# Odd layer by halves of heads: delta core, row stages and output product reordered, gate factor without a quotient

### What does this kernel compute?

```python
def odd_layer(x, ...):
    proj = rmsnorm_2(x, norm_g) @ w_in                       # 2048 -> 6160 columns
    xc, zc, qd, kd, vd, zd, a_pre, b_pre = split_cols(proj, OD_SIZES)
    yc = rg_lru(dwconv(xc) + conv_c_b, ...) * silu(zc)
    q, k, v = split(silu(dwconv([qd, kd, vd])), 3)           # 8 heads of 128
    q, k = l2norm(q), l2norm(k)
    od = gated_delta_chunkwise(q, k, v, sigmoid(b_pre), g)   # chunks of 64, a triangular inverse per chunk and head
    yd = rmsnorm_2(od, onorm_g) * silu(zd)
    return concatenate([yc, yd]) @ w_out                     # added to x: the output

def rg_lru(xconv, gate_w, gate_b, lam):
    a = exp(log_a)
    inp = sqrt(-expm1(2 * log_a)) * (i * xconv)              # the gate factor is under this root
    ...
```

### What does the change do?

The weight columns of od_d are reordered: decay and beta columns first, then q, k, v of heads 0 to 3, the rest of the gates, then q, k, v of heads 4 to 7. Row stages, unit norms and the delta core are done by half, each half's core among the weight tiles of the products. The row stages go round four buffers in place of three. Squares for the norms are one or two large GpSimd multiplications and a VectorE sum in place of ScalarE squares of single heads. The output product is in three parts (chunks 0 to 7, 8 to 11, 12 to 15), and its sum with x lies in space of xA_lo, which is idle by then; the staging and the HBM round trip of y are gone. The gate factor is (1 + decay squared) times x instead of 2x / (1 + x). The pace goes from 1.4 to 1.5.

```diff
-OD_PACE = 1.4
+OD_PACE = 1.5
...
-        g = even_split(4112)
-        self.plan("od_d", "od_w_in_2", range(DC), 2048, [g[-1], *g[:-1]])
+        z = [(3072 + c0, w) for c0, w in even_split(1040)]
+        rows = [(1024 * part + 512 * q, 512) for q in range(2) for part in range(3)]
+        self.plan("od_d", "od_w_in_2", range(DC), 2048, [z[-1], *rows[:3], *z[:-1], *rows[3:]])
         self.plan("od_out_a", "od_w_out_2", range(8), 0, even_split(D))
-        self.plan("od_out_b", "od_w_out_2", range(8, 16), 0, even_split(D))
+        self.plan("od_out_b", "od_w_out_2", range(8, 12), 0, even_split(D))
+        self.plan("od_out_c", "od_w_out_2", range(12, 16), 0, even_split(D))
...
             yield from self.rg_lru()
-            yield from self.delta_rows()
+            yield from self.delta_rates()
+            yield from self.delta_rows(0)
+            yield from self.delta_core(0)
+            yield from self.delta_gates()
+            self.add("delta_norm", h=0)
+            yield from self.delta_rows(1)
+            self.add("delta_gain")
+            yield from self.delta_out(0)
+            yield from self.delta_core(1)
+            self.add("delta_norm", h=4)
+            for _ in range(4):
+                yield
+            yield from self.delta_out(4)
...
             yield from self.product("od_d", "A", range(DC), "evac")
+            self.add("x_back")
+            yield from self.product("od_out_a", "B", range(8), "evac_sum")
+            yield from self.product("od_out_b", "B", range(8, 12), "evac_sum")
...
         interleave(products(), side(), OD_PACE)
-        self.add("stage_load", g=0)
-        self.add("stage_load", g=1)
...
-        fill(core(), self.product("od_out_a", "B", range(8), "evac_stage"))
-        for g in range(4):
-            self.add("y_load", g=g, used=(self.uses[0], self.uses[1]))
-        run(self.product("od_out_b", "B", range(8, 16), "evac_out"))
+        run(self.product("od_out_c", "B", range(12, 16), "evac_out"))
...
     def rg_ratio(n):
-        x, tm = k.view(OD_C + 6144, 8, T)[:, n, :], k.spare[:, :]
+
+        decay, x = (k.view(OD_C + at, 8, T)[:, n, :] for at in (4096, 6144))
         wait.wait_ge(s["rg_powers"], n + 1)
-        dve.tensor_scalar(tm, x, 1.0, None, ALU.add).then_inc(*chain.inc())
-        wait.wait_ge(*chain.done())
-        dve.reciprocal(tm, tm).then_inc(*chain.inc())
-        wait.wait_ge(*chain.done())
-        dve.scalar_tensor_tensor(x, x, 2.0, tm, ALU.mult, ALU.mult).then_inc(s["rg_ratios"], 1)
+        dve.tensor_tensor(k.spare[:, :], decay, decay, ALU.mult).then_inc(*chain.inc())
+        wait.wait_ge(*chain.done())
+        dve.scalar_tensor_tensor(x, k.spare[:, :], 1.0, x, ALU.add, ALU.mult).then_inc(s["rg_ratios"], 1)
...
-    def delta_squares(tt):
...
-        for h in range(16):
-            a.wait_ge(s["delta_squared"], 16 * tt + h)
-            act.activation(junk, x[:, tt, h * P:(h + 1) * P], ACT.Square,
-                           accum_out=st[:, tt, h:h + 1]).then_inc(s["delta_squared"], 1)
...
+    def delta_squares(q):
...
+        for tt in range(TT):
+            t = pool.tensor_tensor(to[:, tt], qk[:, tt], qk[:, tt], ALU.mult)
+        t.then_inc(s["delta_squared"], 1)
+
+    def delta_norm(h):
+        rows = k.view(OD_Q, TT, 3072)[:, :, 2048 + h * P:2560 + h * P]
+        wait.wait_ge(k.bank_read[0], order.at["core_last", h // 4] + 1)
+        pool.tensor_tensor(k.idle("B", 1, slice(12, 16), TT, 512), rows, rows, ALU.mult).then_inc(s["norm_squared"], 1)
...
+    def x_back():
         wait.wait_ge(s["x_stored"], 32)
...
+        wait.wait_ge(s["tile_used"], order.last_tile["od_d"] + 1)
+        for g in range(4):
+            cols = slice(g * 512, (g + 1) * 512)
+            pool.dma_start(k.sums()[:, :, cols], between()[:, :, cols]).then_inc(k.x_returned[g], 16)
```

More of the change, by code:

```diff
@@ L794, in rg_lru, with delta_rates, delta_rows @@
         yield
-    def delta_rows(self):
+    def delta_rates(self):
+        while self.landed("od_d", 4096, 4112) is None:
+            yield
+        self.add("delta_decay", u=self.use(3))
+        for _ in range(6):
+            yield
+        self.add("delta_cols", u=self.use(3))
+        yield
+    def delta_rows(self, q):
+        first = 12 * q
+        tiles = {first + 4 * part + i: 8 * part + 4 * q + i for part in range(3) for i in range(4)}
+        kept = []
         def turn(n):
             u = self.at["delta_turn", n] = self.use(n % 2)
-            self.add("delta_turn", n=n, u=u)
+            self.add("delta_turn", n=n, c=tiles[n], u=u)
         def conv(n):
-            self.add("delta_conv", n=n, u=self.at["delta_turn", n])
+            self.add("delta_conv", n=n, c=tiles[n], u=self.at["delta_turn", n])
         def squash(n):
@@ L812, in keep, with units, delta_gates @@
         def keep(n):
-            self.add("delta_keep", n=n, u=self.at["delta_back", n])
-        while self.landed("od_d", 4096, 4112) is None:
+            self.add("delta_keep", n=n, c=tiles[n], u=self.at["delta_back", n])
+            kept.append(n)
+        def units():
+            self.add("delta_squares", q=q)
             yield
-        self.add("delta_decay", u=self.use(3))
-        for _ in range(6):
             yield
[L820 to L826, removed]
+            self.add("delta_rstd", q=q)
+            yield
             for tt in range(TT):
-                self.add("delta_squares", tt=tt)
+                for h in (4 * q, 8 + 4 * q):
+                    self.add("delta_unit", tt=tt, h=h)
                 yield
[L830 to L834, removed]
+        unit = units()
+        for _ in staggered(range(first, first + 12), [turn, conv, squash, None, None, None, back, keep],
+                           until=lambda n: self.landed("od_d", tiles[n] * P, (tiles[n] + 1) * P)):
+            if first + 7 in kept:
+                next(unit, None)
             yield
+        yield from unit
+    def delta_gates(self):
         for tt in range(TT):
@@ L838, in delta_rows, with delta_core @@
             yield
[L840 to L848, removed]
-            for tt in range(TT):
-                u = self.at["decay", tt] = (self.use(2 * tt), self.use(2 * tt + 1))
-                self.add("core_decay", q=q, tt=tt, u=u)
+    def delta_core(self, q):
+        for i in range(4):
+            b = 2 * (i % 2)
+            self.add("core_turn", q=q, i=i, b=b, u=(self.use(b), self.use(b + 1)))
+        self.at["core_turn", q] = tuple(self.uses)
+        yield
+        for tt in range(TT):
+            u = self.at["decay", tt] = (self.use(2 * tt), self.use(2 * tt + 1))
+            self.add("core_decay", q=q, tt=tt, u=u)
+        yield
+        for tt in range(TT):
+            u = self.at["keys", tt] = (self.use(2 * tt), self.use(2 * tt + 1))
+            self.at["core_keys", q, tt] = u[0]
+            self.add("core_keys", q=q, tt=tt, u=u, u_decay=self.at["decay", tt])
+        yield
+        for lv in (1, 2):
+            for tt in range(TT):
+                self.add("core_mask", q=q, lv=lv, tt=tt)
+        for tt in range(TT):
+            self.add("core_first", q=q, tt=tt, u=self.use(2 * tt))
+        for tt in range(TT):
+            self.add("core_scores", q=q, tt=tt, u=self.at["keys", tt][1], u_decay=self.at["decay", tt][1])
+        yield
+        grown = [self.uses[2 * tt + 1] for tt in range(TT)]
+        for lv in range(1, N_LEVELS - 1):
+            for tt in range(TT):
+                u = self.at["core_join", q, lv, tt] = self.use(2 * tt)
+                self.add("core_join", q=q, lv=lv, tt=tt, u=u)
+                if lv + 2 < N_LEVELS - 1:
+                    self.add("core_mask", q=q, lv=lv + 2, tt=tt)
+            if lv == N_LEVELS - 3:
+                self.add("core_operands", q=q)
@@ L852, in delta_core @@
             yield
             for tt in range(TT):
[L854 to L862, removed]
@@ L863, in delta_core @@
-            for tt in range(TT):
-                self.add("core_scores", q=q, tt=tt, u=self.at["keys", tt][1], u_decay=self.at["decay", tt][1])
-            yield
[L866 to L880, removed]
@@ L881, in delta_core @@
-            for tt in range(TT):
-                self.add("core_bridge", q=q, tt=tt, u=self.use(2 * tt))
-            yield
[L884 to L911, removed]
+                u = (self.use(2 * tt), self.use(2 * tt + 1))
@@ new lines, in delta_core @@
+                self.add("core_grow", q=q, lv=lv, tt=tt, u=u, grown=grown[tt])
+                grown[tt] = self.uses[2 * tt + 1]
+            yield
+        for tt in range(TT):
+            self.add("core_bridge", q=q, tt=tt, u=self.use(2 * tt))
+        yield
+        for tt in range(TT):
+            self.add("core_corner", q=q, tt=tt, u=self.use(2 * tt), grown=grown[tt])
+        yield
+        self.at["core_inverse", q] = self.uses[2]
+        u = (self.use(0), self.use(1))
+        self.add("core_values", q=q, u=u)
@@ new lines, in delta_core, with delta_out @@
+        yield
```

(169 more changed lines are left out.)

4 lines of the change are left out of this document (removed).

### What does the profiler show before the change?

How to read it: one execution, slowest core, us unless ns; L and a number is a source line. 1 busy time by engine, 2 the same in 40 slices (tenths; PEclk the granted TensorE clock), 3 DMA queues, 4 the chain that set the end, 5 groups by cost and what they waited for, 6 DMA issues and landing times.

```text
span 2300.7 us, 28970 instructions
## 1 busy us (share of the span) xinstructions
PE 2182.0 (95%) x11637; PEld 1853.6 (81%) x11637; DVE 1275.3 (55%) x1827; ACT 1107.1 (48%) x1780; POOL 159.0 (7%) x154
## 2 busy tenths in 40 slices
PE   8999989989999999999998999999999998988889
PEld 6789877768888888888887888879977887877777
DVE  5454455465545555555556444655456567766545
ACT  6443444555444444444445445544445555675333
POOL 1001020010000000000001000000002000000331
PEclk9999999989999999999999999999999999999999
DMA  6645444445565565565655665644645644544125
GB/s 226 196 140 157 148 146 150 153 162 185 185 191 192 185 190 192 186 190 192 202 194 180 194 194 180 204 134 141 216 148 185 221 149 133 170 140 150 66 81 195
DMA packets 202470, 393.53 MB, mean 171 GB/s; under 512 B 12753, under 2 KB 51929, under 8 KB 200928
## 3 DMA queue, kind: packets, MB, share of 16 engines
q1 hardware_dynamic: 195072, 361.73, 49.0%
q0 software_dynamic: 7264, 29.95, 3.8%
HBM read 383.17 MB, written 8.45 MB: 170 GB/s over the span
## 4 chain that ended last, share of the span: by engine, by line
PE 86%; DVE 6%; ACT 4%; issue 2%; DMA 1%; POOL 1%; SPq 0%; DVEq 0%; ACTq 0%; POOLq 0%
PE gemm L1126 26%; PE gemm L1128 25%; PE gemm L1127 25%; PE bank L1109 4%; DVE w_lo L2042 2%; ACT w_hi L1639 1%; PE bank L1201 1%; ACT arena L1678 1%; ACT arena L1938 1%; PE bank L1516 0%; DVE spare L2478 0%; PE bank L1506 0%; PE bank L1228 0%; PE bank L1227 0%; DVE arena L2049 0%
## 5 line engine op out<-in xcount | busy, mean ns | idle before, releaser
L2042 DVE TENSOR_TENSOR w_lo<-w_raw,w_hi 128x1024 fp32r<-128x1024 f32 (+5 forms) x712 | 870.0, 1226 | 731.4 <-ACT w_hi L1639 730.0
L1639 ACT ACTIVATE w_hi<-w_raw 128x1024 fp32r<-128x1024 f32 (+5 forms) x712 | 726.7, 1025 | 654.6 <-PE gemm L1128 615.4
L1126 PE MATMUL gemm<-w_hi,xA_hi 128*128 128x512 f32 (+6 forms) x1952 | 763.5, 391 | 12.6 <-DVE w_lo L2042 12.6
L1128 PE MATMUL gemm<-w_hi,xA_lo 128*128 128x512 f32 (+6 forms) x1952 | 745.7, 382 | 0.0
L1127 PE MATMUL gemm<-w_lo,xA_hi 128*128 128x512 f32 (+6 forms) x1952 | 745.4, 382 | 0.0
L1126 PEld LDWEIGHTS gemm<-w_hi,xA_hi 128*128 128x128 f32 x1952 | 372.5, 191 | 73.0 <-DVE w_lo L2042 14.9
L1128 PEld LDWEIGHTS gemm<-w_hi,xA_lo 128*128 128x128 f32 x1952 | 371.3, 190 | 60.4
L1127 PEld LDWEIGHTS gemm<-w_lo,xA_hi 128*128 128x128 f32 x1952 | 372.8, 191 | 56.0
L1126 PE MATMUL gemm<-w_hi,xB_hi 128*128 128x512 f32 x896 | 357.0, 398 | 0.0
L1128 PE MATMUL gemm<-w_hi,xB_lo 128*128 128x512 f32 x896 | 351.3, 392 | 0.0
L1127 PE MATMUL gemm<-w_lo,xB_hi 128*128 128x512 f32 x896 | 350.8, 391 | 0.0
(11 more groups left out here) (336 smaller groups left out, 1252.2 us busy)
## 6 DMA issues: line engine op xcount, KB each, us to landing
w_raw<-in_w_up SPq DMA_DIRECT2D x128, 512.0 KB, 3.7
w_raw<-in_w_down SPq DMA_DIRECT2D x128, 512.0 KB, 3.6
w_raw<-in_ev_w_in SPq DMA_DIRECT2D x112, 512.0 KB, 3.4
w_raw<-in_w_in SPq DMA_DIRECT2D x64, 512.0 KB, 3.8
w_raw<-in_od_w_in SPq DMA_DIRECT2D x64, 458.0 KB, 3.7
w_raw<-in_w_out SPq DMA_DIRECT2D x32, 512.0 KB, 3.4
w_raw<-in_ev_w_out SPq DMA_DIRECT2D x32, 512.0 KB, 4.3
w_raw<-in_od_w_in SPq DMA_DIRECT2D x32, 512.0 KB, 4.0
```

The source lines that it names most:

```text
L1126: pe.matmul(out, xh, hi, start=(k0 + j == 0), stop=False)
L1128: t = pe.matmul(out, xl, hi, start=False, stop=(k0 + j == nk - 1))
L1639: act.activation(k.w_hi[:, j % SPLIT_SLOTS, 0:GRAN * w], piece, ACT.Copy).then_inc(s["w_hi_made"], 1)
L2042: dve.tensor_tensor(k.w_lo[:, slot, cols], k.raw[:, j % RAW_SLOTS, cols], k.w_hi[:, slot, cols].bitcast(F32), ALU.subtract).then_inc(s["w_ ...
```

### How long did it take before?

| | |
|---|---|
| time, median of 3 runs | 2303.07 us (2302.78 to 2304.16) |
| profiled execution | time 2301.96 us, span 2300.7 us |
| TensorE (PE) busy | 2182.0 us, 95% of the span |
| VectorE (DVE) busy | 1275.3 us, 55% |
| ScalarE (ACT) busy | 1107.1 us, 48% |
| GpSimd (POOL) busy | 159.0 us, 7% |
| mean granted TensorE clock | 0.978 of full speed |
| TensorE's share of the chain that ended last | 86% |

### Faster or slower?

Run time went up by 1.7%.

The changed kernel takes 2341.59 us (2340.91 to 2344.5), against 2302.93 us beside it: a ratio of 1.0171, 95% interval 1.0154 to 1.0189. It is 39 us slower; the prediction was 2274 us.

The account below looks back on a forecast made before the run. It took TensorE to bound the odd layer. Returns of 6 to 8, 8 plus 5, and about 10 us were summed to about 33 us; less 4 us for the end, 29 us, giving 2274 us, range 2254 to 2295 us.

Parts of the forecast that it names:

- the opening one: Odd layer: TensorE bounds it, so gains come only where it idles or is clocked down; some 47 us at stake.
- the sum of 33 us: Odd layer: expected returns from the reciprocal, squares and norms, core waits and store of y, about 33 us together.
- The gate factor, put at 6 to 8 us: Recurrent stage: removing a 1.75 us reciprocal per each of eight tiles from VectorE's queue should return 6 to 8 us.
- The row stages, squares and clock: From 2050 to 2120 us: spreading norms, squares on GpSimd, returns about 8 us idle plus 5 us clock loss.
- The cores' waits and the store of y: Both cores and the store of y: weight tiles at every step instead of a few return about 10 us.
- The bare end: New end: second core's norm and output splits have few tiles beside them; 4 us taken off the gain.
- way to the other side: Second core runs past od_out_b, bare before the last eight tiles, some 40 us: about 2312 us; slower given 0.07.

### Why was the prediction wrong?

**The main cause of the measured time: moving x by an odd number of 128-byte steps against w, which made each 512-column product matmul take 233.1 ns instead of 227.2 ns, in the whole kernel.** The change allocates the stationary operand x behind the arena, so that its distance from the moving operand w, 40960 bytes before (a multiple of 256), becomes 123520 (128 past one). With the changed kernel's x put back in its old place and everything else as changed, the kernel took 2307.05 us instead of 2341.59; with x left at the end but 128 bytes further on, 2305.64 us. The kernel before with x alone moved to the end took 2337.01 us instead of 2303.23, and with nothing but 128 bytes of padding in front of x, 2334.94 us; with the same padding in front of all its tensors, w and x together, it took 2298.65 us (2305.86 us without, beside it). In the same 400 us at full clock the five kernels with w and x a multiple of 256 bytes apart pass 1727 to 1732 product matmuls, the three others 1682. The size fits once the clock is taken out. Ahead of the odd layer there are 496 weight tiles of 512 columns with 12 matmuls each; some 5600 of these 5952 matmuls follow one another without a gap at full clock, and 5600 x 5.5 ns (the mean of that whole stretch, 227.4 against 232.9 ns) are 31 us. The odd layer of the changed kernel starts 34.5 us later, but 3.4 us of this are lowered clock, of which each execution has its own amount: this one has 61.4 us at half clock ahead of the odd layer, the one of the kernel before 54.6 us. In the two old kernels in which only the place of x was moved it starts 30.8 and 29.7 us later. With half of the time at half clock taken off, it starts at 1754 to 1755 us in all those five kernels and at 1785 to 1786 us in the three others.

**The step that failed first** was the opening one: that the change can act only in the odd layer, where TensorE stands idle or has a lowered clock, because its matmuls are the same in number and nearly in width. Their number was the same (8544 on the gemm tiles in both); their price was taken for granted. The diff's few lines on the placing of x were read as bookkeeping. No wait and no clock would have shown the cost, only the distance between the starts of two matmuls, or their count in a stretch.

By the Trainium skill (TensorE: Matmul & The Clock Gate, section Step-by-step: what each phase is for), TensorE reads its two operands through independent SBUF ports, and loading weights does not steal read bandwidth from the running matmul. From that alone one would not expect the place of x against w to matter. The runs here differ: 1682 matmuls against 1727 to 1732 at equal clock, by a padding of 128 bytes, and the measurement decides. Why the chip does this is not shown, and offsets other than 0 and 128 were not tried at 512 columns.

**The second failure is the sum of 33 us for the odd layer.** With x placed as before, the kernel's ratio to before is 1.0019 (1.0007 to 1.0032): the change with all its other parts is 4 us slower, not 29 us faster. The odd layer itself took 520.5 us with x put back and 523.2 us with x at the end but 128 bytes further on, against 518.9 us before and 518.7 us before with all tensors 128 bytes further on: 2 to 4 us longer. The terms of the sum were 6 to 8, 8 + 5 and 10 us, which is 29 to 31 us and not 33. One by one:

- The gate factor, put at 6 to 8 us, is the one term that held: alone in the kernel before it gives 2293.55 us against 2305.86, ratio 0.9948 (0.9931 to 0.9964), and the odd layer is 6.5 us shorter in the profile. So the rest of the reordering costs time: 8 to 11 us in the odd layer by the profiles (520.5 us with x put back and 523.2 us with x at the end and 128 bytes on, 512.4 us with the gate factor alone). By the medians it is some 16 us (3.8 us above the kernel before, 12.3 us below it), but these hold lowered clock from ahead of the odd layer too.
- The row stages, squares and clock, put at 13 us, gave nothing that shows. TensorE's idle time in the odd layer (length less busy) was 518.9 - 471.1 = 48 us before, 512.4 - 469.4 = 43 us with the gate factor alone and 520.5 - 471.6 = 49 us with x put back and all the rest changed. These are its stages in the kernel with x put back (od_c, od_d, od_out_a, od_out_b, od_out_c; busy us with counts for the five engines, then granted clock, DMA share and GB/s):

```profile
1788.70:1883.80 95.10, 93.11 (x424) 76.83 (x423) 49.90 (x67) 52.59 (x73) 1.76 (x3) 1.00 0.63 196
1883.80:2152.80 269.00, 242.52 (x1687) 209.48 (x1685) 183.88 (x296) 141.61 (x246) 31.45 (x31) 0.95 0.45 130
2152.80:2232.00 79.20, 71.31 (x637) 59.70 (x635) 54.01 (x88) 34.46 (x66) 23.88 (x27) 0.96 0.44 139
2232.00:2280.80 48.80, 41.10 (x396) 34.52 (x393) 27.36 (x43) 14.81 (x24) 8.50 (x6) 0.93 0.28 87
2280.80:2309.20 28.40, 23.58 (x96) 19.11 (x96) 10.65 (x14) 3.90 (x4) 2.89 (x4) 0.92 0.20 74
```

  and these the stages of the gate factor alone (od_c, od_d, core with od_out_a, od_out_b):

```profile
1785.60:1880.80 95.20, 93.21 (x426) 76.91 (x424) 50.80 (x67) 53.18 (x72) 1.76 (x3) 1.00 0.63 202
1880.80:2108.90 228.10, 207.65 (x1017) 184.74 (x1014) 161.06 (x262) 146.00 (x292) 1.45 (x2) 0.95 0.52 152
2108.90:2249.10 140.20, 124.73 (x1602) 111.60 (x1601) 70.74 (x135) 52.56 (x128) 43.07 (x58) 0.92 0.24 77
2249.10:2298.00 48.90, 43.83 (x195) 35.97 (x193) 22.94 (x27) 13.47 (x14) 6.44 (x9) 1.00 0.62 215
```

  Length times missing clock, summed over the stages, is 22 us in either. The clock is lowered around both cores wherever they stand, and at the end, which had 1.00 and now has 0.92.
- The cores' waits and the store of y, put at 10 us, gave little. TensorE waits four times, up to 2.9 us each, for VectorE's part of the first level of the cores' inverses: 7.9 us in all before, 10.1 us with x put back (total, times, longest; before, then with x put back).

```profile
PE bank L1496 <- DVE arena L2583: 7.9, 4, 2.9
```

```profile
PE bank L1525 <- DVE arena L2600: 10.1, 4, 2.9
```

  TensorE's waits for the GpSimd steps that stood behind the store of y in the second core, 2.1 us before, are gone. The old schedule already gave a weight tile to some of the steps that wait; that an even spread gives each step less cover than VectorE's chain behind it takes is a reading of the trace and was not tried.
- The bare end, put at a cost of 4 us, costs about 10. The prediction took a wait of 4.5 us in the kernel before for one of this place; it stood at 2110 us, where transposes of the first core waited for VectorE's copies (L2363). From 2222 us to its end the kernel before has no wait of TensorE at all. TensorE in the kernel with x put back, from the last tile that has something beside it to the first of the last eight:

```profile
2271.43 0.39 PE L1157 MATMUL gemm<-w_hi,xB_lo 128*128 128x512 f32 x1
2277.73 1.97 PE L1138 MATMUL bank<-const,arena 128*128 128x128 f32 x8 [5.92 <-DVE arena L2664]
2280.78 0.77 PE L1155 MATMUL gemm<-w_hi,xB_hi 128*128 128x512 f32 x1 [1.08 <-DVE xB_lo L2120]
2281.34 0.63 PE L1156 MATMUL gemm<-w_lo,xB_hi 128*128 128x512 f32 x1
```

  Nothing but eight transposes in 9 us, and the matmuls that follow start 0.43 us apart, at the lower of the two clocks, 1.2 GHz, until 2284 us. Before, the output product's second half ran through here without a gap:

```profile
2260.00:2280.00 20.00, 20.00 (x89) 16.54 (x89) 10.82 (x11) 8.08 (x8) 2.16 (x3) 1.00 0.91 320
```

  This alone is about as much as the 8 to 11 us by which the rest of the reordering lengthens the layer; that the end is the cause of them was read from the trace and not tried by itself.

The prediction's way to the other side (2312 us, the second core bare in front of the last tiles) was not what happened: the second core stayed among tiles (TensorE was busy for 19.98 of 20 us from 2220 to 2240 us and again to 2260 us with x put back), and only its norm and split stood bare.

### What carries over to other kernels?

A change in where a matmul's operands lie can be a change to every matmul that reads them: when a diff moves an allocation, compare the distance between the starts of matmuls in a stretch that the diff does not touch before looking at the stage that it does. Here it was enough to keep the stationary and the moving operand a multiple of 256 bytes apart in the partition, for matmuls of 512 columns. Before a difference of a few us is read from two profiles, compare their time at lowered clock in the stretches that the change leaves alone: here it moved the start of the odd layer by up to 10 us between kernels with the same matmuls. And work is hidden only if the steps that wait get the cover: spreading the weight tiles evenly did not shorten the cores' waits here (7.9 us before, 10.1 us after), and the last norm, with no tile beside it, added one of 5.9 us.

### What did the runs show of the hardware?

- Stationary and moving operand, both fp32r, 512 moving columns: 227.2 ns between starts with the operands' offsets equal within 256 bytes, 233.1 ns with offsets 128 bytes apart, at full clock, the same in low and high parts of the partition.
- Narrower product matmuls hardly show it: of 412 columns, 190 ns in the mean both before and after. In such a tile only the first 128 rows lie at the two distances compared; the others start 1648 bytes further on, 112 past a multiple of 256.
- The place of TensorE's lowered clock repeats, its sum does not: ahead of the odd layer 47.8 to 68.3 us at half of the full clock in the eight profiles.
- A VectorE reciprocal of 128x256 took 1754 ns, a multiplication of the same size 420 ns.
